# Later splitting of a weight slot after the first normalisation, and one engine instead of two for the rounded halves in a hybrid encoder layer

### What is the reference?

```
x = LN1(alpha*x + 0.5*SwiGLU_a(x))
x = LN2(alpha*x + W_out[ sig(G_dn)*P_dn(GatedDeltaNet(x)) + sig(G_pool)*P_pool(MultiScalePool(x)) ])
x = LN3(alpha*x + CrossAttn(x, LN_mem(mem)))
x = LN4(alpha*x + 0.5*SwiGLU_b(x))
```

### Which lines change?

In the first normalisation the second slot (slot 1) is no longer split among the steps. ACT's copy moves from behind step 5 to behind the whole loop. POOL's first two parts move from behind steps 6 and 7 to behind the loop, where the other two already stood. In the own tile POOL's `block_lo` goes, with its semaphore `block_lo_last` and PE's wait for it, and DVE's `block_lo` subtracts both halves whole.

```diff
             def split_half(i, s):
                 pe.wait_ge(sem("block_lo"), 2 * i + s + 1)
-                if s:
-                    pe.wait_ge(sem("block_lo_last"), i + 1)
...
                 if i < OWN:
                     normalise("ln1", i, X)
-                if i in (0, 5):
-                    split_gu(S_QKV + i // 5, i // 5)
+                if i == 0:
+                    split_gu(S_QKV, 0)
+            split_gu(S_QKV + 1, 1)
...
                     if t <= 4:
                         split_part(S_QKV, 0, t - 1)
-                    elif t >= 6:
-                        split_part(S_QKV + 1, 1, t - 6)
-            for part in (2, 3):
+            for part in range(4):
                 split_part(S_QKV + 1, 1, part)
...
-            def block_lo(i):
-
-                pool.wait_ge(sem("block_hi"), 2 * i + 2)
-                n = half_size(i, 1)
-                r, buf = slice(2048 + n // 2, 2048 + n), BUF[B_SPLIT + i]
-                tt(RING_R[buf][:, r], RING[buf][:, r], WHI[i % 2][1][:, n // 2:n].bitcast(F32), ALU.subtract)\
-                    .then_inc(sem("block_lo_last"), 1)
-
-            own_rstd(0)
             for i in range(3):
-                block_lo(i)
-            own_rstd(1)
-            for i in range(3, len(SPLIT_BLOCKS)):
-                if half_size(i, 1):
-                    block_lo(i)
-            own_rstd(2)
+                own_rstd(i)
...
                 for s in halves:
-                    n = half_size(i, s) // (1 + s)
+                    n = half_size(i, s)
```

### What does the profiler show before the change?

One profiled execution on the slowest core, in us unless ns is written; L12 is line 12 of the kernel. 1 busy time (PEld: TensorE's weight loads), 2 busy tenths in 40 slices (PEclk: granted clock), 3 DMA queues, 4 the chain that ended last, 5 costly groups with the idle time before them and its releaser, 6 DMA issues.

```text
span 1293.3 us, 16234 instructions; the slowest of 8 cores (1279.1 to 1293.3 us)
## 1 busy us (share of the span) xinstructions
PE 1249.8 (97%) x6492; PEld 1046.8 (81%) x6492; DVE 767.4 (59%) x1178; ACT 437.3 (34%) x743; POOL 234.1 (18%) x196
## 2 busy tenths in 40 slices
PE   6999999999999999999999879999999999999997
PEld 6888888888888888888888766888898887598886
DVE  5565666657575656666565684466334343248997
ACT  3643131322223231313232242335343321144663
POOL 2311010101010110101010384104121101013543
PEclk9999999999999999999999989999999999988887
DMA  8822121212112021212120311024611112999980
GB/s 244 251 86 75 33 80 35 65 34 65 50 49 68 31 82 34 66 34 81 33 65 19 117 33 52 17 65 123 212 66 67 66 66 68 317 301 303 305 268 17
DMA packets 91371, 130.59 MB, mean 101 GB/s; under 512 B 4896, under 2 KB 65952, under 8 KB 91168
## 3 DMA queue, kind: packets, MB, share of 16 engines
q1 hardware_dynamic: 89632, 127.45, 31.9%
q10 hardware_dynamic: 1664, 2.10, 0.5%
HBM read 126.91 MB, written 2.62 MB: 100 GB/s over the span
## 4 chain that ended last, share of the span: by engine, by line
PE 89%; DVE 5%; POOL 2%; ACT 2%; DMA 2%; issue 1%; SPq 0%; ACTq 0%; DVEq 0%; POOLq 0%
PE PS L773 11%; PE PS L776 11%; PE PS L775 11%; PE PS L701 9%; PE PS L702 9%; PE PS L703 9%; PE PS L1005 3%; PE PS L1059 3%; PE PS L1071 3%; PE PS L1182 3%; PE PS L1184 3%; PE PS L1183 3%; PE PS L935 3%; PE PS L930 2%; PE PS L1148 1%; PE PS L1123 1%
## 5 line engine op out<-in xcount | busy, mean ns | idle before, releaser
L773 PE MATMUL PS<-XBh,UH 128*128 128x512 f32 x616 | 240.0, 390 | 1.2 <-DVE UL L1887 1.2
L775 PE MATMUL PS<-XBl,UH 128*128 128x512 f32 x616 | 239.7, 389 | 0.0
L776 PE MATMUL PS<-XBh,UL 128*128 128x512 f32 x616 | 239.6, 389 | 0.0
L1638 POOL TENSOR_TENSOR HL<-HF,HH 128x512 fp32r<-128x512 f32 x44 | 56.9, 1293 | 597.7 <-ACT HH L1334 597.7
L701 PE MATMUL PS<-UH,HH 128*128 128x512 f32 x352 | 138.3, 393 | 6.2 <-DVE X L1867 3.2
L702 PE MATMUL PS<-UL,HH 128*128 128x512 f32 x352 | 137.7, 391 | 0.0
L703 PE MATMUL PS<-UH,HL 128*128 128x512 f32 x352 | 137.5, 391 | 0.0
L773 PEld LDWEIGHTS PS<-XBh,UH 128*128 128x128 f32 x616 | 115.6, 188 | 26.2 <-DVE UL L1887 2.3
L776 PEld LDWEIGHTS PS<-XBh,UL 128*128 128x128 f32 x616 | 115.7, 188 | 24.0
L775 PEld LDWEIGHTS PS<-XBl,UH 128*128 128x128 f32 x616 | 115.7, 188 | 23.9
L1900 DVE TENSOR_TENSOR X<-X,PS 128x512 f32<-128x512 f32 x144 | 97.2, 686 | 50.3 <-PE PS L703 48.4
(11 more groups left out here) (291 smaller groups left out, 2290.5 us busy)
## 6 DMA issues: line engine op xcount, KB each, us to landing
RING<-in_w_in SPq DMA_DIRECT2D x6, 2048.0 KB, 15.4
GR<-in_ffn_w_gate SPq DMA_DIRECT2D x22, 512.0 KB, 3.9
GR<-in_ffn_w_up SPq DMA_DIRECT2D x22, 512.0 KB, 3.8
UF<-in_ffn_w_down SPq DMA_DIRECT2D x44, 256.0 KB, 2.7
RING<-in_ffn_w_gate SPq DMA_DIRECT2D x11, 1024.0 KB, 14.5
RING<-in_ffn_w_up SPq DMA_DIRECT2D x11, 1024.0 KB, 14.3
RING<-in_ffn_w_down SPq DMA_DIRECT2D x5, 2048.0 KB, 15.7
KW<-in_xa_wk SPq DMA_DIRECT2D x4, 1024.0 KB, 10.2
```

The costliest lines, as they stand in the source:

```text
L773: mm(out, UH[u][:, k, :], XBh[operand][:, k, :], start=(opens and k == 0), stop=False, skip_group_check=True)
L775: mm(out, UH[u][:, k, :], XBl[operand][:, k, :], start=False, stop=False, skip_group_check=True)
L776: last = mm(out, UL[u][:, k, :], XBh[operand][:, k, :], start=False, stop=(k == 3), skip_group_check=True)
L1638: tt(HL[to], HF[to], HH[to].bitcast(F32), ALU.subtract).then_inc(h_lo, 1)
```

### What were the times without the change?

| | us |
|---|---|
| three runs | 1292.82, 1315.15, 1426.24 |
| their median | 1315.15 |
| profiled execution, its own time | 1295.06 |
| its span, slowest core (core 0) | 1293.3 |
| fastest core's span (core 3) | 1279.1 |

### Did it help?

About level: a run takes 0.49% less time than it did.

The changed kernel took **1287.1 us** (median of 7 runs, 1285.15 to 1380.68) beside 1293.59 us for the kernel before (median of 7, 1290.81 to 1429.58). Ratio of the runs: **0.9951, interval 0.9940 to 0.9962**, 6.3 us less: a gain clear of the noise, though far inside 2%. Runs in which the cores of one die were longer at a lower clock, as at 1380.68 and 1429.58, are left out of the ratio. The profiled execution took 1287.62 us with a span of 1285.8, against a forecast sum of 1288.8.

What follows compares the result with a forecast made beforehand. PE was taken as the bound, full in both feed-forwards, with idle time in the first normalisation and at LN3. Core 4, slowest: 1292.3 - 4.6 - 0.7 = 1287.0, plus 1.8 around the span, 1288.8 us; range 1283 to 1312.

Steps and rivals of the forecast that it cites:

- ACT's copy is the stall, and leaving the loop ends it: First normalisation: ACT's copy waits for slot 1's transfer; moving it gains 5.7 us on core 0, 4.6 on core 4.
- rival B: First normalisation: PE's 0.5 us gaps are followed by half rate; gain only 3 to 4 us, 1291 to 1293; chance 0.06.
- The moved work is hidden: Behind the first normalisation: ABl ready by 790.9 at worst, wanted at 792.3; cost taken as 0, range 0 to 1 us.
- From there PE is the bound, as before: First normalisation, from tile 6's turn: 5.4 us to tile 7's turn, 3.7 to project(1), which starts 5.7 us earlier.
- LN3 0.7 us: LN3 in the own tile: PE's turn starts at 1175.5, not 1176.19, right after the dummies; 0.7 us gained.
- The gain there is 0, since PE is full: Own tile's subtractions: DVE alone takes 84 us, 98.7 before, but PE is busy throughout, so no gain.
- The sum: Whole kernel: 5.7 and 0.7 us off core 0, 4.6 and 0.7 off core 4; 1288.8 us in total.
- D: Own tile's SwiGLU_b blocks: DVE becomes the bound from 2.9 us per subtraction; slower, 1306 us at 3.4; chance 0.03.
- E: First feed-forward's 590 us: clock falls from 1.00 to 0.81, some 70 us slower, 1360 us; chance 0.04.
- F: Own tile: clock 1.00 on every core, 12% of 107 us gained, 1275 us; chance 0.03.
- C: Whole kernel: typical run resembles the 1315.15 us one, giving 1308.9 and up to 1315; chance 0.13.
- G: First normalisation: another wait at tile 6 replaces the idle time, nothing gained on the path, 1294 us; chance 0.03.

Runs made afterwards that it cites:

- e3: Kernel before with only POOL's four parts of slot 1 moved behind the loop, ACT's copy still behind step 5: ratio 0.9979 to the kernel before.
- e4: Changed kernel with ACT's copy of slot 1 back in the loop, behind step 7: ratio 0.9953 to the kernel before.
- e2: Changed kernel with slot 1's split put back into the loops, so only the own tile's edit remains: ratio 0.9956 to the kernel before.
- g3: Changed kernel run a third time without any edit, on chip c: ratio 0.9968 to the kernel before.
- e1: Kernel before with only slot 1's split (ACT's copy and POOL's parts) moved behind the loop: ratio 0.9964 to the kernel before.
- f3: Changed kernel without the 8 dummies ahead of tile 7's turn and with 14 instead of 22 at LN3: ratio 0.9868 to the kernel before.
- f4: Changed kernel, ACT's copy behind step 7, first-inverse waits filled, fewer dummies at both turns: median span 1272.3 us against 1280.8 before, no ratio.
- g2: Changed kernel with first-inverse waits filled by dummies and the 8 dummies ahead of tile 7's turn cut: 1286.12 us, ratio 0.9931 to the kernel before.

### Why was the prediction right, and where it was wrong?

- **ACT's copy is the stall, and leaving the loop ends it: right.** e3 shows that POOL's parts have no share in it. 23.7 us from tile 3's turn to project(1) were forecast, 23.62 measured; 5.7 us on core 0, 5.8 measured, and on core 4 4.6, 4.66 measured (28.27 against 23.61). The detail holds too: tile 6's turn was to come 14.6 us behind tile 3's (772.4 against 757.8) and comes 14.4 behind it; waits of 0.58 and 0.25 us at the turns of tiles 5 and 6 took nothing from the clock there (rival B fell).
- **The moved work is hidden: right.** The forecast gave ABl a cover of 3.1 us, or 1.4 in the worse case. It had over 3, since POOL's four parts took 5.86 us and not 6.3 to 8. e4 shows that a place 13 us earlier changes nothing.
- **"From there PE is the bound, as before": wrong by omission.** The sum carried the 5.7 us to the end at par. On 28 of 46 cores 3.2 or 4.8 us of it went again at the first inverses, as PE's clock fell to half behind waits of 1.38 and 0.67 us. The prediction had weighed gaps of that size (rival B), but only in the normalisation, and took from the kernel before that short gaps are harmless. At the first inverses that was true only of the kernel before.
- **LN3 0.7 us: right at a clock of 0.81,** where the dummies are late next. PE does stand once more behind the turn, where the prediction has it stand nowhere: 0.75 us at 1178.36 before, 0.97 at 1176.99 after. At full clock the idle time at the turn was 2.51 us, and all of it went (e2): 2.7 us, and the half rate behind it.
- **"The gain there is 0, since PE is full": right only at 0.81.** From LN3's turn to the end it is 117 us before and after on cores at 0.81 (117.0 to 117.2 in g3). At full clock DVE had been the bound, 39.22 of 40 us, and the own tile's part is worth 4 to 6 us (e2), LN3's 2.7 among them, and more on a core where no transfer is late. The cores 2 and 3 of the first profile showed that, but the prediction took the cores as alike there and read only cores 0, 3 and 4 of the spans. The size of DVE's work was right: 84 us forecast, 82.9 measured, 2.287 us each.
- **The level of the own tile's clock: missed.** 0.83 to 0.86 in this profile in place of 0.81 came with 6.3 us on core 0, a term that the sum doesn't have. In the profile on chip c (g3) the same kernel is at 0.81 on all eight. On the others most cores have means between 0.94 and 1.00, and there a mean below 1.00 is no level: such cores are at 1.00, but for 3 to 10 us at 0.50 behind waits for late blocks. What puts a core at 0.81 isn't settled by these runs; it isn't the change alone, since the kernel before had 1.00 on two cores and 0.81 on six.
- **The sum: right in size through compensation.** On the chip where before and after both stand at 0.81 (chip c) the gain is 4.1 us and not 6.4, short by about what the half rate takes.
- **Rivals.** D (DVE becomes the bound) is the reverse of what happened: 2.29 us is below its point of 2.9. That point holds at 0.81. With the 0.226 us of a matmul at 1.00 the same sum gives 2.5 us as an estimate, and the kernel before, at a mean of 2.71, stood above it: DVE was the bound already. E did not come. The first feed-forward is at 1.00 in the profile after, as it was the earlier trace rows:

```profile
640.00:700.00 60.00, 60.00 (x266) 49.67 (x266) 37.16 (x57) 16.43 (x29) 5.18 (x4) 1.00 0.19 53
```

In other profiles pairs of cores do fall short there: e1's core 3 has a mean of 0.95 over the first 590 us and tile 3's turn at 773.1, 18 us late. The change doesn't seem to bring it on, as the runs of the kernel before hold cores with the same figures (1297 to 1303 us, mean clock 0.97).

- **The other rivals.** F came in part: no core of the profile after is at 1.00 there, but the means of all are above 0.81. C stayed a matter of single runs: the two highest were at 1426.24 and 1429.58 us before and at 1353.09 and 1380.68 after. On chips a, b and d the median of the kernel before is 1303.4 to 1303.9 us, though, so on those the typical run is some 10 us longer than the 1293.59 of this one, in C's direction. G fell with the first turn.

### What carries over to other kernels?

Copies that wait for a transfer don't belong in an in-order queue ahead of work on the critical path; move the consumer of the transfer, and look first which of the two moved instructions was the one that waited. A gain of a few us in one stage is only there when it is found at the end too: compare the granted clock of all later stages on every core, and fill PE's short waits with dummy products where the clock falls behind them, since a pattern that was harmless need not stay so. And ask at each of the clock's levels who is the bound: "PE is full" at 0.81 says nothing about the cores that run at 1.00.

### What did the runs show of the hardware?

- The same two waits of PE (1.38 and 0.67 us, with 0.66 us of work between them) are followed by about 7 or about 10 us at 1.2 GHz on 28 of 46 cores, or on none of 32, as a stall of 4 us some 120 us earlier decides. That costs 3.2 or 4.8 us. Dummies that leave 0.25 and 0.23 us of waiting keep it away on 28 of 28. At LN3 a wait of 2.51 us is followed by 3 to 7 us at 1.2 GHz on 24 of 24 cores, and one of 1.20 us (f3, f4) by 3 us on 6 of 14.
- The cores of one die needn't share a level: in g2, cores 0 and 1 run the own tile at 1.00 (core 1 but for its 7 us at 0.50, a mean of 0.96) while 2 and 3 are at 0.81, with the same program. The Trainium skill, "TensorE: Matmul & The Clock Gate", Part 1, tells of a limit of 13/16 that takes the whole die; the level is the one seen here (0.81), the whole die is not.
- DVE and POOL exclude each other rather than share. Core 0, second convolution, beside POOL's subtraction for slot 2 and six memsets behind it:

```profile
800.82 6.16 DVE L2034 TENSOR_SCALAR CACC<-RAW,CONVW 128x512 f32<-128x512 f32 x2 [0.22 <-DVE ABROWS L2045]
...
798.88 4.63 POOL L1622 TENSOR_TENSOR GUl<-GUraw,GUh 128x2048 fp32r<-128x2048 f32 x1 [8.08 <-ACT GUh L1250]
803.45 2.86 POOL L1704 MEMSET MM<- 128x512 f32 x6
```

The first of DVE's two took 5.77 us, until POOL was through at 806.3, and the second 0.47. Two of them take 0.88 us where POOL is idle (at 817.39), and took 1.94 in the rows of the first convolution above, beside POOL's parts. The Trainium skill, "SBUF — State Buffer", "Who interferes with whom", says that the one that starts first gets the shared ports for its whole instruction and the other is blocked. The trace agrees with it for the subtraction, which ended at 803.5. DVE then stayed blocked through the six memsets as well, so here it waited for a train of POOL's instructions and not for one. The 98.7 us of DVE's divided subtractions against 82.9 us of whole ones agree too.
